# Exchanging the rotary pairs of q and k by small DMAs instead of TensorE products, in a hybrid decoder layer

**Profiler page.** The page is one execution under the profiler, slowest core; times in us unless marked ns, Lnnn a source line. Parts: engine busy times, 40 slices in busy tenths (PEclk is TensorE's granted clock), DMA queues, the critical chain, the costliest instruction groups (busy, mean ns, idle before and its releaser), DMA issues. The chain is left out here.

```text
span 2327.8 us, 34680 instructions
## 1 busy us (share of the span) xinstructions
PE 2151.9 (92%) x12285; PEld 1638.9 (70%) x12286; DVE 1501.1 (64%) x1543; ACT 1239.5 (53%) x1413; POOL 606.7 (26%) x586
## 2 busy tenths in 40 slices
PE   5989999898999857999999999999999999999993
PEld 4756887675788625777777777777777777777762
DVE  4454335546433344888776677667889987888872
ACT  3275223427423213777556565556677766666753
POOL 1062000038000032335322232223233332333321
PEclk8999999999999957999999999999999999999996
DMA  7311332630133245999888898889999998999965
GB/s 238 86 33 33 95 104 87 194 82 15 50 95 109 89 170 183 387 369 342 303 280 283 288 317 282 300 281 309 337 342 371 370 316 306 331 317 344 373 223 176
DMA packets 224996, 536.03 MB, mean 230 GB/s; under 512 B 27289, under 2 KB 104378, under 8 KB 224874
## 3 DMA queue, kind: packets, MB, share of 16 engines
q1 hardware_dynamic: 199722, 482.42, 57.9%
q0 software_dynamic: 24784, 52.25, 8.9%
q10 hardware_dynamic: 432, 0.59, 0.1%
HBM read 496.29 MB, written 38.92 MB: 230 GB/s over the span
## 5 line engine op out<-in xcount | busy, mean ns | idle before, releaser
L1311 DVE TENSOR_TENSOR w_lo_e<-raw_e,w_hi_e 128x2048 fp32r<-128x2048 f32 x384 | 872.7, 2290 | 247.8 <-ACT w_hi_e L1180 247.8
L1180 ACT ACTIVATE w_hi_e<-raw_e 128x2048 fp32r<-128x2048 f32 x384 | 727.6, 1910 | 98.4 <-PE banks L1431 98.2
L1426 PE MATMUL banks<-w_hi_e,x_hi 128*128 128x512 f32 x1024 | 334.9, 408 | 21.2 <-issue 18.9
L1426 PE MATMUL banks<-w_hi_e,x_lo 128*128 128x512 f32 x1024 | 322.8, 396 | 0.0
L1431 PE MATMUL banks<-w_lo_e,x_hi 128*128 128x512 f32 x1024 | 281.2, 396 | 0.3
L450 DVE TENSOR_TENSOR w_lo_m<-raw_m,w_hi_m 128x2048 fp32r<-128x2048 f32 (+2 forms) x56 | 117.6, 2100 | 207.3 <-ACT w_hi_m L445 206.9
L1426 PEld LDWEIGHTS banks<-w_hi_e,x_hi 128*128 128x128 f32 x1024 | 183.6, 190 | 73.0 <-issue 36.8
L1431 PEld LDWEIGHTS banks<-w_lo_e,x_hi 128*128 128x128 f32 x1024 | 193.2, 189 | 47.4 <-DVE w_lo_e L1311 2.5
L1426 PEld LDWEIGHTS banks<-w_hi_e,x_lo 128*128 128x128 f32 x1024 | 193.9, 189 | 45.5
L595 PE MATMUL banks<-h_hi,w_hi_m 128*128 128x512 f32 x496 | 203.1, 409 | 17.0 <-DMA bias_rows<-in_pool_scale 13.0
L597 PE MATMUL banks<-h_hi,w_lo_m 128*128 128x512 f32 x496 | 194.4, 392 | 0.0
(11 more groups left out here) (265 smaller groups left out, 3164.1 us busy)
## 6 DMA issues: line engine op xcount, KB each, us to landing
raw_e<-in_w_up SPq DMA_DIRECT2D x256, 1024.0 KB, 10.9
raw_e<-in_w_down SPq DMA_DIRECT2D x128, 1024.0 KB, 12.0
raw_m<-in_w_in SPq DMA_DIRECT2D x34, 512.0 KB, 5.3
raw_m<-in_w_in SPq DMA_DIRECT2D x12, 1024.0 KB, 6.2
xs<-in_x SPq DMA_DIRECT2D x16, 512.0 KB, 6.4
raw_m<-in_w_attn_br SPq DMA_DIRECT2D x16, 512.0 KB, 4.0
raw_m<-in_w_out SPq DMA_DIRECT2D x8, 1024.0 KB, 5.0
raw_m<-in_w_pool_br SPq DMA_DIRECT2D x16, 256.0 KB, 4.4
```

The lines of the kernel that those rows point to most:

```text
L1180: nc.scalar.activation(w_hi[:, h, :], raw[:, r, :], ACT.Copy).then_inc(hi_done, 1)
L1311: nc.vector.tensor_tensor(w_lo[:, h, :], raw[:, r, :], w_hi[:, h, :].bitcast(F32), ALU.subtract).then_inc(lo_done, 1)
L1426: nc.tensor.matmul(ps[:, bank + c, :], m[:, 2 * s + i, :], whi[:, i, 512 * c:512 * c + 512], start=s == 0 and i == 0 and which == 0, stop= ...
```

**Starting point.**

| what | value |
| --- | --- |
| time, median of 3 runs | 2330.01 us (2329.59 to 2331.7) |
| profiled execution | 2329.43 us, span 2327.8 us |
| TensorE (PE) busy, share of the span | 2151.9 us, 92% |
| VectorE (DVE) | 1501.1 us, 64% |
| ScalarE (ACT) | 1239.5 us, 53% |
| GpSimd (POOL) | 606.7 us, 26% |
| granted TensorE clock, mean | 0.965 |
| 38 to 142 us (projections of the first half, start of attention): PE, DVE, ACT busy of 104 us | 99.92, 46.74, 35.24 us |
| swap products (L623) in that stretch | 20 instructions, 10.23 us busy |
| DMA share there | 0.32 |

**Reference program.**

```python
h = rmsnorm(x, norm1_g[l])
proj = jnp.einsum('bsd,de->bse', h, w_in[l]) + b_in[l]       # q | k | v | u_pool | gates
...
def partial_rope(t, positions):
    half = ROPE_DIM // 2                                     # 8
    ...
    tr = t[..., :ROPE_DIM].astype(jnp.float32)
    t1, t2 = tr[..., :half], tr[..., half:]
    rot = jnp.concatenate([t1 * cos - t2 * sin, t2 * cos + t1 * sin], axis=-1).astype(t.dtype)
    return jnp.concatenate([rot, t[..., ROPE_DIM:]], axis=-1)
```

**Patch.** The swap matrix and its products are gone. ScalarE, after it has evicted tile t, issues four DMAs for tile t-1, if that is a q or k tile: they copy 8 rows each (8 x 512 float32) of the evicted tile into the exchanged rows of one of two buffers, which are parts of the buffer `gate` (`pair_of`). VectorE rotates tile t-2 at its step t, in the pair buffer. The sign of the exchange moves from the swap matrix into the frequencies, and so into the sine; the rows outside the rotated channels have a sine of zero. VectorE's three operations per tile stay.

```diff
@@ rope_freqs / shape_constants @@
-            col[h * HD + j, 0] = f[j % half]
+            col[h * HD + j, 0] = f[j % half] if j >= half else -f[j % half]
...
-    swap = np.zeros((P, P), np.float32)
...
-N_CONSTS = 19
+N_CONSTS = 18
@@ mixer @@
+    pair_of = [gate[:, 0, :], gate[:, 2, :]]
...
-    rope_ready, rope_done = sem("rope_ready"), sem("rope_done")
+    rope_done = sem("rope_done")
+    rope_moved = [sem("rope_moved_even"), sem("rope_moved_odd")]
@@ ScalarE @@
+        def move_pairs(hf, ri):
+
+            ti = ROPED[ri]
+            src = k[:, ti, P:] if ti < 2 else q[:, ti - 3, :]
+            act.wait_ge(proj_evac, hf * NPE + ti + 1)
+            act.wait_ge(rope_done, hf * len(ROPED) + max(ri - 1, 0))
+            half = ROPE_DIM // 2
+            for h in range(0, P, HD):
+                act.dma_start(pair_of[ri % 2][h:h + half, :], src[h + half:h + 2 * half, :]).then_inc(rope_moved[ri % 2], 16)
+                act.dma_start(pair_of[ri % 2][h + half:h + 2 * half, :], src[h:h + half, :]).then_inc(rope_moved[ri % 2], 16)
...
                     nc.scalar.activation(to, ps[:, ti % 2, :], ACT.Identity, bias=bias[:, b:b + 1]).then_inc(proj_evac, 1)
+                if ti - 1 in ROPED:
+                    move_pairs(hf, ROPED.index(ti - 1))
                 s = tile_slot[ti]
                 if ti == slot_last[s]:
                     hi_part(act, hf, s + 2)
@@ TensorE @@
-            def rope(ri):
-
-                ti = ROPED[ri]
-                src = k[:, ti, P:] if ti < 2 else q[:, ti - 3, :]
-                pe.wait_ge(proj_evac, hf * NPE + ti + 1)
-                if ri >= 2:
-                    pe.wait_ge(rope_done, hf * len(ROPED) + ri - 1)
-                nc.tensor.matmul(ps[:, 2 + ri % 2, :], swap[:], src, start=True, stop=True).then_inc(rope_ready, 1)
...
-                while roped < len(ROPED) and ROPED[roped] < ti:
-                    rope(roped)
-                    roped += 1
@@ VectorE @@
-                elif ti in ROPED:
-                    ri = ROPED.index(ti)
-                    qt = k[:, ti, P:] if ti < 2 else q[:, ti - 3, :]
-                    dve.wait_ge(rope_ready, hf * len(ROPED) + ri + 1)
-                    nc.vector.tensor_tensor(gate[:, 0, :], ps[:, 2 + ri % 2, :], sin[:], ALU.mult)
+                if ti - 2 in ROPED:
+                    ri = ROPED.index(ti - 2)
+                    qt = k[:, ti - 2, P:] if ti < 4 else q[:, ti - 5, :]
+                    pair = pair_of[ri % 2]
+                    dve.wait_ge(rope_moved[ri % 2], 64 * (hf * len(ROPED) // 2 + ri // 2 + 1))
+                    nc.vector.tensor_tensor(pair, pair, sin[:], ALU.mult)
                     st.link(nc.vector.tensor_tensor(qt, qt, cos[:], ALU.mult))
-                    nc.vector.tensor_tensor(qt, qt, gate[:, 0, :], ALU.add).then_inc(rope_done, 1)
+                    nc.vector.tensor_tensor(qt, qt, pair, ALU.add).then_inc(rope_done, 1)
                     dve.wait_ge(rope_done, hf * len(ROPED) + ri + 1)
```

More of the change, by code:

```diff
@@ L92, in rope_freqs @@
         for j in range(ROPE_DIM):
-            col[h * HD + j, 0] = f[j % half]
+            col[h * HD + j, 0] = f[j % half] if j >= half else -f[j % half]
     return col
 def shape_constants():
-    half = ROPE_DIM // 2
-    swap = np.zeros((P, P), np.float32)
[L101 to L104, removed]
     q, k = np.arange(P)[:, None], np.arange(2 * P)[None, :]
@@ L114, in shape_constants @@
         "c_before": np.triu(np.ones((P, P), np.float32), 1),
-        "c_swap": swap,
         "c_masks": masks,
@@ L158, in decoder_layer @@
                   w_pool_br, w_out, norm2_g, w_router, b_router, w_up, b_up, w_down, b_down, normf_g,
-                  c_ident, c_before, c_swap, c_masks, c_freq, c_fix, out):
+                  c_ident, c_before, c_masks, c_freq, c_fix, out):
     x_rows = x[0]
@@ L183, in decoder_layer @@
             mixer(nc, scope, keep, x_rows, positions, norm1_g, w_in, b_in, attn_sinks, w_attn, pool_w[0],
-                  pool_scale, w_pool, w_o, norm2_g, w_router[0], b_router, c_ident, c_before, c_swap,
+                  pool_scale, w_pool, w_o, norm2_g, w_router[0], b_router, c_ident, c_before,
                   c_masks, c_freq, c_fix, x2_dram, h2_dram, slot_dram, item_dram, b_down[0])
@@ L194, in mixer @@
 def mixer(nc, scope, keep, x_rows, positions, norm1_g, w_in, b_in, attn_sinks, w_attn, pool_w,
-          pool_scale, w_pool, w_o, norm2_g, w_router, b_router, c_ident, c_before, c_swap, c_masks,
+          pool_scale, w_pool, w_o, norm2_g, w_router, b_router, c_ident, c_before, c_masks,
           c_freq, c_fix, x2_dram, h2_dram, slot_dram, item_dram, b_down):
@@ L208, in mixer @@
     ones = sb("ones", [P, P])
-    swap = sb("swap", [P, P])
     masks = sb("masks", [P, 2, 2 * P])
@@ L363, in load_constants @@
     def load_constants(sp):
-        consts = [(before[:], c_before), (swap[:], c_swap), (masks[:], c_masks), (fix[:], c_fix), (g2_row[:], norm2_g[0:1, :].to_broadcast([P, D])),
+        consts = [(before[:], c_before), (masks[:], c_masks), (fix[:], c_fix), (g2_row[:], norm2_g[0:1, :].to_broadcast([P, D])),
                   (bv_row[:], b_in[0:1, O_V:O_U].to_broadcast([P, P])), (br_row[:], b_router[0:1, :].to_broadcast([P, E])),
@@ L614, in _ @@
         for hf in range(2):
-            def rope(ri):
-                ti = ROPED[ri]
-                src = k[:, ti, P:] if ti < 2 else q[:, ti - 3, :]
-                pe.wait_ge(proj_evac, hf * NPE + ti + 1)
-                if ri >= 2:
-                    pe.wait_ge(rope_done, hf * len(ROPED) + ri - 1)
-                nc.tensor.matmul(ps[:, 2 + ri % 2, :], swap[:], src, start=True, stop=True).then_inc(rope_ready, 1)
-            roped = 0
             for ti, name in enumerate(TILES):
```

**Predicted.** The prediction took TensorE to bound the projections, where the change acts. Its terms summed as 2330.0 - 18.0 - 0.4 + 3.0 = 2314.6 us, given as 2315 us, 8 times in 10 between 2310 and 2320.

**Outcome.** The edit hardly moved the run time (-0.47%).

The changed kernel takes 2320.48 us (2316.87 to 2321.34, 5 runs) against 2330.86 us (2329.59 to 2331.7, 5 runs) on the same chip: 10.4 us less, a ratio of 0.9953 with a 95% interval of 0.9939 to 0.9967. The forecast was 2315 us.

What follows compares the result with a forecast made beforehand.

Steps and rivals of the forecast that it cites:

- The removed products: Projections on TensorE: ten swap products in each half at 0.90 us each go, 18.0 us off the path.
- One constant less ahead of the first tile: Ahead of the first tile: one constant less to issue gives perhaps 0.4 us more.
- The wait ahead of the first q tile: After k1: four issues delay ScalarE's weight split, stalling TensorE some 1.5 us in each half, 3 us in all.
- Two tiles of slack: VectorE's rotation in the projections: same three operations, only later, with two tiles of slack for the DMAs to land.
- 7.1 of 10.9 us for ScalarE: ScalarE over two roped tiles: evictions 2 x 0.69, weight split 1.91, issues 3.8, together 7.1 us of 10.9.
- The strongest way to slower: Issues block ScalarE 3.3 us each, adding some 170 us less the 18 saved, near 2480 us; slower: 0.04.

**Why the prediction was right in its direction and too high in its gain.**

The forecast was 2315 us, 15.4 us less than before, with a range of 2310 to 2320; the kernel took 2320.48 us, 10.4 us less and half a microsecond above that range. The removed products were the gain, and the place of the main loss was foreseen. The size of that loss was not, and a second loss was put at nothing.

- **The removed products, 20 x 0.90 = 18.0 us on the path: right.** TensorE bounds the projections, and its products do follow one another without a gap. With neither swap products nor DMAs (a kernel that leaves the exchange out) the two halves became 9.00 and 8.98 us shorter (80.20 to 71.20, 81.36 to 72.38 us), and the whole kernel 19.3 us faster (1.2 us more were won ahead of k1's eviction, at 44.66 instead of 45.90). This is the main cause of the gain.
- **One constant less ahead of the first tile, 0.4 us: not told apart.** The first product began 0.53 us sooner (31.66 to 31.13). But in the five kernels with one constant less it began anywhere between 30.94 and 32.09 us. The eviction of the second k tile (k1) came between 44.27 and 46.49 us in them, partly since TensorE's granted clock rose from 0.50 to 1.00 at different moments of the first tile, between 34 and 38 us.
- **The wait ahead of the first q tile, 1.5 us in each half: right place, size too small, and this is the main cause of the shortfall.** The split of the weights for that tile stands behind four DMA issues on ScalarE. The term was 3.0 us for both halves; it measured 4.25 and 2.10, 6.35 us together. Three things were mis-sized in it. The issues had been priced by those at the start of the kernel, 0.45 us each; a copy within the on-chip buffer took 0.63 us with 0.66 between starts, and the very first 1.24. So the split began 3.39 us after k1's eviction in the first half and 2.80 us in the second, instead of 2.5, and TensorE's idle time was 2.38 and 1.77 us, 1.15 more than forecast. Each wait cost some 0.3 us beyond its idle time, 0.7 in all. And in the first half the granted clock was 0.53 for 3.6 us behind the wait, the 1.2 GHz level; that cost about 1.5 us, since this half took 75.46 us, and 73.92 with four pair buffers, where the clock stayed at 1.00 behind the same wait; neither kernel had another wait in that half. These three make up the 3.35 us by which the term was too small. That the place and the order are the cause is shown by moving that one split ahead of the DMAs: the two waits were gone, the 6.35 us came back (those of the clock among them), the clock stayed at 1.00, and the kernel took 2314.11 us, 6.4 less. Halving the number of DMAs shortened the waits by 1.31 and 1.32 us, two issues each.
- **"Two tiles of slack", and 7.1 of 10.9 us for ScalarE: the sum was of the wrong kind, and the cost of the two pair buffers was put at nothing.** ScalarE is not short of time. But in its queue an issue that waits for a free pair buffer holds back the eviction and the weight split behind it. VectorE frees that buffer with its rotation, and in VectorE's program its own part of the split before stands ahead of the rotation. So split, rotation, issues and next split form a loop, which takes 11.8 us for two tiles against 10.9 of products. In the first half its slack lasted; in the second TensorE waited 0.17 and 0.88 us for weights. With four pair buffers those waits vanished and the second half fell from 76.20 to 74.44 us, by 1.76. The kernel took 2318.37 us, 2.1 less, in ranges that overlap. So it is a second cause, and a smaller one.
- **The strongest way to slower, issues that block ScalarE for 3.3 us each: did not happen.** The longest took 1.24 us in the changed kernel. VectorE never waited for a copy to land.

The terms for the two halves are then 18.0 - 4.25 - 2.10 - 1.76 = 9.9 us, what the timelines show (4.74 + 5.16). Against the forecast, the wait took 3.35 us too much and the loop 1.76, 5.1 of the 5.9 us between 2314.6 and 2320.48. The remaining 0.8 us is less than what the rest of the program varies by. From the end of the second half to the end of the span the six profiled kernels took between 1805.9 and 1808.9 us, though their programs are the same there: in the traces before and after, the second half ended 10.2 us sooner and the span 8.2.

In the Trainium skill, the page "DMA: Bandwidth & Descriptors", section "Issuing engines are not separate DMA queues", calls the time on the sequencer to initiate a DMA "usually small relative to the DMA itself". Here an issue took 0.63 us for 16 KB. The profile shows no landing time for these copies, so no run here shows how that compares; but the issue was the part that counted, since nothing waited for the data.

**What stays open.** Whether the lower clock belongs to the change: it followed the 2.4 us wait in the profiled execution of the changed kernel, and did not follow the same wait of 2.39 us in the execution with four pair buffers. The runs of the changed kernel spread over 4.5 us, and over 1.9 us with the split moved ahead; a fall of the clock in some of them would fit, but no run here shows how often it occurs. Neither of the two kernels without a wait ahead of the first q tile had a fall behind it. In the Trainium skill, the page "TensorE: Matmul & The Clock Gate", section "What's actually happening", says that the point at which the clock rises at the start is run-variable, for one and the same kernel; no kernel here was profiled twice, but the rise between 34 and 38 us in six kernels is of that kind.

Open too is a small part behind the second half. The two kernels without copies (before the change, and with the exchange left out) took 1806.4 and 1805.9 us there, the four with copies 1807.3 to 1808.9. One execution of each does not tell whether this belongs to the copies.

**What to carry to other kernels.**

Price a DMA that a computing engine issues by its issue on that engine's queue, from a row of the same kind of copy, and then look at what stands behind it in that program: the average load of ScalarE was forecast at 7.1 of 10.9 us, while the one weight split without slack was 2.8 us late. Put work that another engine waits for ahead of the issues; they then run beside it. And where an issue waits for a buffer that is freed through the same engine's later work, follow the loop once round and compare its period with that of the bound engine, since a loop that is 0.9 us too long per round only shows after its slack is gone.

**What the runs showed of the hardware that was not expected.**

- ScalarE's issues of copies within the on-chip buffer took 0.63 us (0.45 us for a constant from memory at the start of the same kernel), and the first of them 1.24 us in each of the four kernels that issued any. A few single later ones took 0.95 to 1.26 us.
- An issue ran beside the activation ahead of it, not beside the one behind it: the first began 0.06 us after the eviction had started (44.97 and 44.91), and with the split put ahead of the four in the program, three of them overlapped it or the eviction before it (45.04 to 47.61, the split from 45.48 to 47.39), while the activation behind four issues started only when they were over (48.30). In the Trainium skill, the page "PSUM — Partial Sum Buffer", section "Engine vs sequencer instructions", tells instructions of an engine's datapath from those that its sequencer executes (it names nops and semaphore operations), and calls ScalarE's queue strict FIFO. These rows agree if a DMA issue is taken as one of the second kind.
- The granted clock can fall to the 1.2 GHz level behind a wait of 2.4 us in the middle of dense products, for 3.6 us (granted clock 0.53), and can also stay up behind the same wait (1.00). The fall cost about 1.5 us, by the lengths of the half with and without it, 75.46 and 73.92 us.
- A wait of TensorE cost some 0.3 us more than the idle time shown: one half of the projections was 1.41 us longer than without the wait for an idle time of 1.07, 0.76 for 0.45, 2.06 for 1.77, 2.72 for 2.39, each with the clock at 1.00.
